# GpSimd takes over the residual add at the norm entries of a two-layer hybrid decoder

**Profile.** How to read it: one execution, slowest core, us unless ns; L and a number is a source line. 1 busy time by engine, 2 the same in 40 slices (tenths; PEclk the granted TensorE clock), 3 DMA queues, 4 the chain that set the end, 5 groups by cost and what they waited for, 6 DMA issues and landing times.

```text
span 2108.1 us, 33629 instructions
## 1 busy us (share of the span) xinstructions
PE 1993.1 (95%) x11692; PEld 1551.2 (74%) x11692; DVE 941.1 (45%) x1688; ACT 793.3 (38%) x1276; POOL 1010.4 (48%) x1231
## 2 busy tenths in 40 slices
PE   7999999999998999999889999999999989999995
PEld 5876757777676888888668767567776768888884
DVE  6737865323431513314277478743234324223143
ACT  6434355234424422222353343642354253222134
POOL 5444524315376546557544444251253666555573
PEclk9999999999998999999899999999999999999997
DMA  4222311011222223222212222111121223322232
GB/s 173 71 81 70 100 31 51 31 42 61 61 80 80 85 96 99 96 93 100 72 58 82 80 80 80 42 50 32 32 80 51 72 78 100 100 99 90 90 110 90
DMA packets 50362, 161.87 MB, mean 77 GB/s; under 512 B 5280, under 2 KB 13600, under 8 KB 49952
## 3 DMA queue, kind: packets, MB, share of 16 engines
q1 hardware_dynamic: 49056, 157.05, 22.7%
q10 hardware_dynamic: 1152, 2.86, 0.4%
HBM read 157.79 MB, written 2.10 MB: 76 GB/s over the span
## 4 chain that ended last, share of the span: by engine, by line
issue 52%; POOL 42%; PE 3%; POOLq 1%; DVE 1%; DMA 0%; ACT 0%; SPq 0%; DVEq 0%; ACTq 0%
POOL w_lo L1449 21%; POOL w_lo L1479 17%; POOL slab L1469 2%; PE bank L554 1%; PE bank L556 1%; PE bank L555 1%; POOL rstd L1458 1%; POOL slab L1490 1%; POOLq L1476 0%; POOL slab L1472 0%; DMA w_raw<-wproj 0%; POOLq L1445 0%; DVE u_lo L1548 0%; DVE u_hi L1559 0%; DVE u_lo L1560 0%
## 5 line engine op out<-in xcount | busy, mean ns | idle before, releaser
L1449 POOL TENSOR_TENSOR w_lo<-w_raw,w_hi 128x256 fp32r<-128x256 f32 x624 | 499.5, 832 | 747.8 <-ACT w_hi L1064 747.4
L554 PE MATMUL bank<-hn_hi,w_hi 128*128 128x512 f32 x1312 | 547.2, 417 | 19.0 <-DVE hn_lo L1548 17.5
L1479 POOL TENSOR_TENSOR w_lo<-w_raw,w_hi 128x256 fp32r<-128x256 f32 x512 | 382.8, 779 | 300.2 <-ACT w_hi L1409 300.2
L555 PE MATMUL bank<-hn_lo,w_hi 128*128 128x512 f32 x1312 | 515.2, 393 | 0.0
L556 PE MATMUL bank<-hn_hi,w_lo 128*128 128x512 f32 x1312 | 515.0, 393 | 0.0
L554 PEld LDWEIGHTS bank<-hn_hi,w_hi 128*128 128x128 f32 x1312 | 247.9, 189 | 97.7 <-issue 25.1
L554 PE MATMUL bank<-u_hi,w_hi 128*128 128x512 f32 x736 | 295.6, 402 | 23.5 <-POOL w_lo L1441 11.3
L1409 ACT ACTIVATE w_hi<-w_raw 128x1024 fp32r<-128x1024 f32 x128 | 135.8, 1061 | 437.9 <-DMA w_raw<-wrest 413.1
L556 PE MATMUL bank<-u_hi,w_lo 128*128 128x512 f32 x736 | 291.4, 396 | 0.0
L555 PE MATMUL bank<-u_lo,w_hi 128*128 128x512 f32 x736 | 291.2, 396 | 0.0
L556 PEld LDWEIGHTS bank<-hn_hi,w_lo 128*128 128x128 f32 x1312 | 248.1, 189 | 53.6
(11 more groups left out here) (316 smaller groups left out, 2541.6 us busy)
## 6 DMA issues: line engine op xcount, KB each, us to landing
w_raw<-wrest SPq DMA_DIRECT2D x144, 512.0 KB, 3.4
w_raw<-wmerge SPq DMA_DIRECT2D x80, 512.0 KB, 3.5
w_raw<-wproj SPq DMA_DIRECT2D x64, 512.0 KB, 3.5
x<-x_in SPq DMA_DIRECT2D x4, 512.0 KB, 7.0
slab<-rope ACTq DMA_DIRECT2D x2, 1024.0 KB, 5.1
out<-x SPq DMA_DIRECT2D x4, 512.0 KB, 2.6
con<-tables SPq DMA_DIRECT2D x1, 898.0 KB, 11.2
slab<-masks SPq DMA_DIRECT2D x1, 896.0 KB, 12.8
```

The source lines that it names most:

```text
L554: mm(o_, stat[0], mov[0], start=first, stop=False)
L555: mm(o_, stat[0], mov[1], start=False, stop=False)
L1449: ins = pool.tensor_tensor(wlo[:, s_, cs], wraw[:, s_, cs], whi[:, s_, cs].bitcast(f32), SUB)
L1479: ins = pool.tensor_tensor(wlo[:, s_, cs], wraw[:, s_, cs], whi[:, s_, cs].bitcast(f32), SUB)
```

**Timings so far.**

- median of 3 runs: 2109.57 us (2109.12 to 2148.02)
- the profiled execution: 2109.9 us, span 2108.1 us
- mean granted TensorE clock: 0.977
- PE busy: 1993.1 us (95%)
- DVE busy: 941.1 us (45%)
- ACT busy: 793.3 us (38%)
- POOL busy: 1010.4 us (48%)
- line 1552, DVE scales the update, x32: mean 745 ns; before it 105.3 us idle until `rstd` (line 1162)
- line 1544, DVE adds to x, x32: 681 ns (median 682)
- line 1548, DVE low part, x32: median 744 ns
- line 554, PE waiting for `hn_lo` of line 1548: 17.5 us
- line 1472, POOL clears `acc` (128 x 4096), x2: mean 3512 ns

**Computes.**

```python
h = rms_norm(x, norm_mix_pre[l])
proj = h @ w_in[l]
# four causal mixers y_a, y_b, y_c, y_d on columns of proj, gated and merged
mix = merged.astype(x.dtype) @ w_out[l]
x = x + rms_norm(mix, norm_mix_post[l])
hm = rms_norm(x, norm_mlp_pre[l])
u = jax.nn.relu(hm @ w_up[l])
x = x + rms_norm(jnp.square(u) @ w_down[l], norm_mlp_post[l])
```

**Patch.** The four entries are two calls of `residual_enter` per layer, for two layers. VectorE keeps the scaling and the low part; the 8 adds of each entry are issued on GpSimd (`update_x`), each when its tile is scaled, through a new signal `update_scaled`. On GpSimd they stand, for the first entry, ahead of the clearing of `acc`, and for the second behind the last split of weights and the last sum of squares. ScalarE and the store still wait for `x_updated`.

```diff
+        scaled = signal("update_scaled", 2 * KT)
...
-        dve_step = signal("dve_step", 177)
+        dve_step = signal("dve_step", 161)
...
+                def update_x(src, first):
+                    for m in range(KT):
+                        pool.wait_ge(*scaled.at(L, first + m + 1))
+                        pool.tensor_tensor(x[:, m, :], x[:, m, :], src[:, m, :], ADD).then_inc(*x_tiles.up())
+
...
+                update_x(mix, 0)
                 pool.wait_ge(*m_split.at(L, KT))
                 pool.sem_inc(carrier, 1)
                 pool.memset(acc[:, :, :], 0.0).then_inc(*acc0.up())
...
+                update_x(acc, KT)
...
                     dve.wait_ge(*rstd_done.at(L, j))
-                    base = dve_step.count
-
-                    def add(m):
-                        dve.wait_ge(*dve_step.at(L, base + m + 1))
-                        tt(x[:, m, :], x[:, m, :], src[:, m, :], ADD).then_inc(*x_tiles.up())
...
                     for m in range(KT + 2):
                         if m < KT:
-                            stt(src[:, m, :], src[:, m, :], pcol(gain, m), rstd[:, :], MUL, MUL).then_inc(*dve_step.up())
-                        if 0 < m <= KT:
-                            add(m - 1)
+                            stt(src[:, m, :], src[:, m, :], pcol(gain, m), rstd[:, :], MUL, MUL).then_inc(*scaled.up())
                         if m > 1:
                             lo(m - 2)
```

**Predicted.** VectorE was taken to pace the norm entries; with GpSimd's adds at 2.18 us a tile each entry grows from 15.7 to 18.8 us. Four entries at 3.1 add 12 us: 2121 us, range 2106 to 2129.

**After the run.** New time over old: 1.0075, so slower.

| | before | after |
|---|---|---|
| median | 2109.57 us (of 3 executions, lowest 2109.12) | 2125.59 us (of 4, lowest 2124.33) |
| median of all five | 2110.31 us | 2125.88 us |
| ratio, 95% interval | | 1.0075 (1.0055 to 1.0095) |
| profiled execution, span | 2109.9, 2108.1 us | 2124.3, 2122.4 us |
| DVE busy, POOL busy | 941.1, 1010.4 us | 954.3, 1066.9 us |

The kernel became 0.75% slower, 16.0 us between the medians (11.6 to 20.0 by the interval). Some executions of every kernel here ran in a slower state of the chip (2140 us and more), and but for the row of all five the medians leave them out; the trace of the run with idle adds is from one, so only its VectorE and GpSimd durations are used.

The account below looks back on a forecast made before the run.

Parts of the forecast that it names:

- The bound: At the four norm entries VectorE paces the kernel at 1.93 us a tile; TensorE waits for the low parts.
- The cause: At the norm entries, VectorE and GpSimd, both with two SBUF operands, slow each other: scaling 1.22 us instead of 0.74.
- The size: At each norm entry: 2.2 us a tile, and 18.8 us against 15.7, so 3.1 more.
- the pace: GpSimd's adds at the norm entries: 1.09 us per block of 256, 2.18 for 512 elements, against 1.28 alone.
- the same sum: One norm entry: 0.7 first scaling, eight adds 17.4, less about 0.7, plus 0.7 high part, 0.7 low part: 18.8 us.
- the clearing of the accumulator: GpSimd's 3.5 us memset, moved behind the adds, ahead of the fourth weight chunk's split: given nothing, TensorE having work in hand.
- The sum: Four norm entries at 3.1 us more each make 12 us; at the last, the store of x comes later.
- The rival for a faster kernel: At the norm entries scalings and add hardly disturb each other; ScalarE's 1.34 us paces, 3.4 us gained each: 2096 us; no chance given.

Follow-up runs that it names:

- the run with idle adds: The kernel before, plus one GpSimd add of 128 x 512 per tile at each entry, into a buffer nobody reads: 2136.11 us, 1.0120 of the kernel before.

**Why the prediction was right.**

**The bound.** The prediction said that at the norm entries VectorE's turn per tile, 1.93 us, paces the kernel, so a longer turn ends in the time. It does: each of the four entries became 3.4 to 3.5 us longer, and the span 14.3 us. TensorE's waits for the low parts of these entries rose from 24.1 to 31.9 us. With the adds moved at two of the four entries only, the kernel took 2117.00 us against 2109.94, about half of the loss.

**The cause.** The prediction said that taking the add (0.61 us) from VectorE doesn't shorten the turn, because the scaling and the low part read two operands from SBUF, as GpSimd's add does, and such instructions hold each other up. It rested on a scaling of 1.22 us instead of 0.74 beside GpSimd's splits of weights. That is the main cause of the 16.0 us by which the kernel became slower (2109.57 to 2125.59), and it is shown: with the reciprocal root in PSUM, all else as in the changed kernel, the scaling fell from 1.76 to 0.74 us beside the same adds, an entry from 19.22 to 15.05 us, and the kernel to 2108.66 us, 0.9995 of before (0.9984 to 1.0006). And with adds on GpSimd whose result nobody needs, beside VectorE's own full work, the kernel took 2136.11 us against 2109.94. The Trainium skill, "SBUF — State Buffer", section "Who interferes with whom", says that a VectorE instruction with two SBUF inputs contends with a GpSimd instruction that reads SBUF, not with one that only writes, and that one with at most one SBUF input, outside the two-port modes, doesn't. The traces agree in all three: 1.76 us for the scaling beside the add; 2.08 us for three scalings beside the clearing, against 3.08 beside the add; 0.74 with the second input in PSUM.

**The size.** The prediction gave 2.18 us a tile and 18.8 us an entry; measured were 2.36, once the turn is steady, and 19.2. The mis-sized term is the pace. I took GpSimd for the engine that runs without a gap, at 1.09 us per 256 elements, the rate of its weight splits beside a busy VectorE. In fact VectorE ran without a gap and GpSimd stood idle 0.63 us in each steady turn, until the next tile was scaled. Part of the near hit is luck: eight adds at the true 2.36 would have made the same sum 20.3 us. It came out near 19.2 because the first three adds end only 1.7 us apart, as VectorE starts one instruction beside each of them and not two, which the sum didn't have. All eight adds together took 16.8 us (682.07 to 698.91) where the sum had 17.4.

The steady turn is better read as three instructions that mostly take turns. Undisturbed they need, from start to start, 1.24 us (an add of this size on GpSimd, which in the kernel before starts at 645.01, its successor at 646.25, with VectorE idle), 0.66 (scaling) and 0.66 (low part), 2.56 together; the turn measured 2.36, so some 0.2 overlap.

```profile
646.25 2.83 POOL L1449 TENSOR_TENSOR w_lo<-w_raw,w_hi 128x256 fp32r<-128x256 f32 x4
```

With the root in PSUM only add and low part exclude each other: 1.24 + 0.66 = 1.90, less the same 0.2, 1.70, and 1.69 was measured. The 0.2 is read from these turns and not derived, and it isn't a constant: beside the idle adds the same count gives 1.24 + 0.66 + 0.61 + 0.66 - 0.2 = 2.97 us, and the turn was 2.71. There GpSimd's add began 0.16 us into VectorE's own add and was lengthened by only 0.14 us (1.42 against 1.28 alone).

The Trainium skill, "SBUF — State Buffer", section "SBUF: two separate sides", calls the shared pair of ports an exclusive lock, held for the whole instruction. The measurements come near it but show some overlap, and they decide: with instructions that strictly take turns the turn of the changed kernel would be 2.56 us and was 2.36, and the one beside the idle adds would be 3.17 and was 2.71.

**What was given nothing.** The prediction gave nothing to the clearing of the accumulator (3.5 us), which stands behind the adds now. With the clearing put ahead of them the kernel took 2124.03 and 2123.51 us, against 2124.33 to 2126.24 of the changed kernel, and TensorE's wait for GpSimd's low parts of weights fell only from 4.4 to 4.1 us. That the order gives or takes nothing at all isn't shown; the 3.5 us, twice, that a delay in full would cost is excluded.

**The sum.** The prediction added four entries at 3.1 us, 12 in all, and came to 2121 us. Measured per entry, 3.4 to 3.5 us, they make 13.9. Of the 14.3 us between the two profiled spans 1.7 arose before the first changed instruction ran and 12.6 behind it. The 1.7 I take for scatter between executions, which is argued, not shown; that 12.6 came through and not 13.9 stays open.

**The rival for a faster kernel**, 2096 us, needed scaling and low part undisturbed by the add, so that ScalarE's 1.34 us a tile would set the pace. Even with the scaling freed, the low part took 1.11 us beside the add instead of 0.74, and the turn stayed at 1.69 us, not 1.34.

**What to carry to other kernels.**

Before work is moved from VectorE to GpSimd to run beside it, ask of each VectorE instruction that will overlap whether it has two operands in SBUF while GpSimd's instruction reads SBUF. If so, an estimate from added times (here 1.24 + 0.66 + 0.66 = 2.56 us, measured 2.36) comes nearer than one from the longest of them. Here the move loses because GpSimd needs 1.24 us for what cost VectorE 0.61. If one VectorE operand can lie in PSUM, as the reciprocal root could, that instruction is free of it. With the root there the moved adds cost nothing, and gained nothing clear of the noise (0.9995 of before).

**What the hardware showed beside that.**

In these traces the hold-up falls on the instruction that starts second: beside the idle adds two of VectorE's three instructions kept their 0.74 and 0.68 us and the third, begun 0.44 us into the add, took 1.52. GpSimd is held up too: in the changed kernel its add takes 1.72 us where it took 1.28 alone, since it starts while a low part is running. It doesn't lose the same each time: the idle add that starts into VectorE's add takes 1.42. Why that is less, no run shows. A duration in the profile thus contains the time in which the instruction was blocked, and "busy" rises (VectorE by 13.2 us) where work was taken away.
